# Two joined edits in a two-block kernel: the order of the last weight tiles of the first mixture, and 3 MB of the second mixture's weights loaded during the recurrence

## The diff under test

Four things are changed together.

- First mixture: the down tile of expert 30 is loaded ahead of the up tiles of expert 31, and these two are each loaded in two halves of K (both first halves, then both second halves; the latter count on a semaphore of their own). TensorE does the whole of expert 30 (turn, down, combine) before the up products of expert 31, and waits for the second halves between k = 1 and k = 2. VectorE's order follows. The loops are one turn shorter, and the last experts are written out.
- Recurrence: its operands are laid out anew in the arena (PF, KKn, GG, BON, SG, AA, VTOK, PP, KTOK), the output YY goes to where the mixer's output stands, and the squares to a place of their own (GS).
- Second mixture: half of down tile (0, 0), 1 MB, and up tile 0 of expert 1, 2 MB, are issued during the recurrence; before, the former waited for `step_full` 10, and the latter for the mixer's output. The wait counts for down tiles grow by the additional piece.
- Two semaphores are merged with others (`hid_step`, `zeros_ready`), in code that the compact path does not run.

```diff
-        PF = v3(AR[:, 0:3072], 12)
+        PF = v3(AR[:, 4096:7168], 12)
-        KKn, GG, BON, YY = c3(3072), c3(5376), c3(6144), c3(6912)
+        KKn, GG, BON, GS = c3(7168), c3(0), c3(768), c3(3328)
         MIX = hT
+        YY = MIX[:, 5:8, :]
...
             order = [(0, 0), (0, 1)]
-            for e in range(1, 12):
+            for e in range(1, NE1 - 1):
                 order += [(e, 0), (e, 1), (e - 1, 2)]
+            order += [(NE1 - 2, 2), (NE1 - 1, 0), (NE1 - 1, 1), (NE1 - 1, 2)]
...
+            def up_half(at, part):
+                e, kind = order[at]
+                h = slice(2 * part, 2 * part + 2)
+                src = A[("exp_w1", "exp_w3")[kind]][e].rearrange("(p h k) n -> p h k n", h=2, k=4)
+                dst = tile_at1(at, (8, 512)).rearrange("p (h k) n -> p h k n", h=2)
+                sp.dma_start(dst[:, :, h], src[:, :, h]).then_inc(
+                    S("last_halves_loaded") if part else loaded[(N1 + ring1(at)) % RING], 16)
...
+            for at in (3 * NE1 - 3, 3 * NE1 - 2):
+                given_back(at - RING)
+                up_half(at, 0)
+            for at in (3 * NE1 - 3, 3 * NE1 - 2):
+                up_half(at, 1)
+            given_back(3 * NE1 - 1 - RING)
+            tile1(*order[3 * NE1 - 1], 3 * NE1 - 1)
...
             down_tile(0, 1)
+            sp.wait_ge(S("mixer_inputs"), 4)
+            down_tile(0, 0, slice(0, 2))
+            sp.wait_ge(S("prep_ready"), 8)
+            up_tile(1, 0, 4)
             sp.wait_ge(S("step_full"), 2 * NC4 + 2)
-            down_tile(0, 0)
+            down_tile(0, 0, slice(2, 4))
             tile_read(sp, N2 + 1 - RING)
...
             sp.wait_ge(S("mix_ready"), 2)
             sp.wait_ge(S("strips_added"), 4)
-            up_tile(1, 0, 4)
             for m in range(1, 4):
                 tile_read(sp, N2 + 2 + m - RING)
                 up_tile(1, m, 4 + m)
...
                 for k in range(4):
+                    if pos == 3 * NE1 - 3 and k == 2:
+                        pe.wait_ge(S("last_halves_loaded"), 32)
...
-                for m in range(4):
-                    expert(NE1 - 12, 8 + m, 23 + 3 * m, m == 3)
+                for m in range(3):
+                    expert(0, NE1 - 4 + m, 3 * NE1 - 13 + 3 * m)
+                turn_compact(0, NE1 - 2)
+                pe.wait_ge(S("xe1_ready"), NE1)
+                down_compact(0, NE1 - 2, 3 * NE1 - 4)
+                combine(0, NE1 - 2)
+                up_compact(0, NE1 - 1, 3 * NE1 - 3)
                 turn_compact(0, NE1 - 1)
...
-                        pe.wait_ge(down_loaded[0], turn * 48 + (48 * (e // 4) + (48, 0, 64, 80)[e % 4]))
+                        pe.wait_ge(down_loaded[0], turn * 48 + (48 * (e // 4) + (64, 0, 80, 96)[e % 4]))
...
-                for at in range(NE1 - 4, NE1):
+                for at in range(NE1 - 4, NE1 - 1):
                     hidden1(0, at)
                     gained(0, at - 1)
-                    if at < NE1 - 1:
-                        picked(0, at + 1)
+                    picked(0, at + 1)
+                gained(0, NE1 - 2)
+                hidden1(0, NE1 - 1)
                 gained(0, NE1 - 1)
```

More of the change, by code:

```diff
@@ L505, in build @@
         CU = ring[:, wide:wide + 3 * 288].rearrange("p (a b) -> p a b", a=3)
-        PF = v3(AR[:, 0:3072], 12)
+        PF = v3(AR[:, 4096:7168], 12)
         R_, K_, V_ = PF[:, 0:3], PF[:, 3:6], PF[:, 6:9]
-        KKn, GG, BON, YY = c3(3072), c3(5376), c3(6144), c3(6912)
+        KKn, GG, BON, GS = c3(7168), c3(0), c3(768), c3(3328)
         MIX = hT
+        YY = MIX[:, 5:8, :]
         CV = MIX[:, 2:5, :]
-        SG = [c3(3840), ring[:, wide + 1242:wide + 2010].rearrange("p (a b) -> p a b", a=3)]
-        AA = [c3(4608), PF[:, 9:12]]
+        SG = [c3(2304), ring[:, wide + 1242:wide + 2010].rearrange("p (a b) -> p a b", a=3)]
+        AA = [c3(3072), PF[:, 9:12]]
         KKs = c3(17792)
         TMc = AR[:, 18560:18816]
-        VTOK = v3(AR[:, 7680:8448], TT)
+        VTOK = v3(AR[:, 1536:2304], TT)
         late4, late5 = ((N2 - 1 + k) % RING * TILE for k in (2, 3))
@@ L526, in build @@
         RHS = [v3(AR[:, 11136:11904], HEADS6), v3(ring[:, late5 + 2688:late5 + 3456], HEADS6)]
-        PP = [v3(AR[:, o:o + 576], HEADS6) for o in (14208, 15552)]
+        PP = [v3(AR[:, o:o + 576], HEADS6) for o in (14464, 15808)]
         PTOK, PR_ = [a[:, :, 0:64] for a in PP], [a[:, :, 64:96] for a in PP]
-        KTOK = [AR[:, 14784:15168], AR[:, 15168:15552]]
+        KTOK = [AR[:, 15040:15424], AR[:, 15424:15808]]
         WU = [v3(ring[:, late4 + 768 * d:late4 + 768 * d + 768], HEADS6) for d in range(2)]
@@ L540, in build @@
         router_roots = []
-        part = AR[:, 4096:5120]
+        part = AR[:, 2304:3328]
         PAIRS = (((0, 0), (1, 1)), ((0, 1), (1, 0)))
@@ L696, in _ @@
                 tile1(*order[at], at)
-            with sp.Fori(0, NE1 // 4 - 2) as i:
+            with sp.Fori(0, NE1 // 4 - 3) as i:
                 for at in range(23, 35):
@@ L701, in _ @@
                     tile1(i * 4 + e, kind, at)
-            sp.wait_ge(S("up_full"), 4 * (NE1 - 1))
-            tile1(NE1 - 1, 2, 3 * NE1 - 1)
+            def up_half(at, part):
[5 more added lines that the diff above has]
+                    S("last_halves_loaded") if part else loaded[(N1 + ring1(at)) % RING], 16)
+            for at in range(3 * NE1 - 13, 3 * NE1 - 3):
+                given_back(at - RING)
+                tile1(*order[at], at)
+            for at in (3 * NE1 - 3, 3 * NE1 - 2):
+                given_back(at - RING)
+                up_half(at, 0)
[3 more added lines that the diff above has]
+            tile1(*order[3 * NE1 - 1], 3 * NE1 - 1)
             for n in range(R2, N2):
@@ L711, in up_tile, with down_tile @@
                 sp.dma_start(up_slots[k], src).then_inc(up_loaded[k // 2], 16)
-            def down_tile(e, m):
+            def down_tile(e, m, rows=slice(0, 4)):
                 src = pxk(A["w_e_down_2"][e][m * 512:(m + 1) * 512, :])
-                sp.dma_start(down_slots[m], src).then_inc(down_loaded[m], 16)
+                sp.dma_start(down_slots[m][:, rows, :], src[:, rows, :]).then_inc(down_loaded[m], 16)
             def third_tile(e):
@@ L2047, in up @@
                     arrived1(turn, pos + m)
+                if pos == 3 * NE1 - 3:
+                    pe.wait_ge(S("last_halves_loaded"), 32)
                 for f in range(4):
@@ L2119, in combine, with expert @@
                     ins.then_inc(S(("first_done", "down_done")[t]), 1)
-            def expert(turn, at, pos, last=False):
+            def expert(turn, at, pos):
                 pe.wait_ge(S("xe1_ready"), turn + (at + 1))
@@ L2125, in expert @@
                 turn_compact(turn, at - 1)
-                if not last:
-                    pick(turn, at + 1)
+                pick(turn, at + 1)
                 down_compact(turn, at - 1, pos + 2)
-                if not last:
-                    place_rows(turn, at + 1)
+                place_rows(turn, at + 1)
                 combine(turn, at - 1)
@@ L2176, in all_experts @@
                     down(0, 2 + m, 10 + 3 * m)
-                with pe.Fori(0, NE1 // 4 - 2) as i:
+                with pe.Fori(0, NE1 // 4 - 3) as i:
                     for m in range(4):
@@ L2180, in all_experts @@
                         down(i * 4, 7 + m, 25 + 3 * m)
+                for m in range(3):
+                    up(0, NE1 - 4 + m, 3 * NE1 - 13 + 3 * m)
+                    down(0, NE1 - 5 + m, 3 * NE1 - 11 + 3 * m)
+                down(0, NE1 - 2, 3 * NE1 - 4)
+                up(0, NE1 - 1, 3 * NE1 - 3)
                 down(0, NE1 - 1, 3 * NE1 - 1)
@@ L2205, in _ @@
                     is_out(pe, max(q for q in range(turn[0]) if q % BANKS == b))
-                pe.wait_ge(S("zeros_ready"), 1)
+                pe.wait_ge(S("comb_ready"), 2)
                 for b in range(4, 8):
@@ L2540, in variance @@
                 for c in range(3):
-                    ins = mm(bank(j)[:, 2 * c:2 * c + 2], c3(3072)[:, c, t * P:(t + 1) * P], msk("bone")[:, 0:P:64])
+                    ins = mm(bank(j)[:, 2 * c:2 * c + 2], GS[:, c, t * P:(t + 1) * P], msk("bone")[:, 0:P:64])
                 fills(ins, j)
@@ L3180, in hidden @@
                         dve.wait_ge(S("down_done"), turn + at)
-                    tt(hid[:, f, :], silu[:, f, :], wb, ALU.mult).then_inc(S("hid_step"), 1)
-                    dve.wait_ge(S("hid_step"), turn * 4 + (4 * at + f + 1))
+                    tt(hid[:, f, :], silu[:, f, :], wb, ALU.mult).then_inc(S("part_ready"), 1)
+                    dve.wait_ge(S("part_ready"), turn * 4 + (4 * at + f + 1))
                     tt(hid[:, f, :], hid[:, f, :], ps[:, f * 512 + 256:f * 512 + 512], ALU.mult)\
@@ L3220, in _ @@
                         picked(i * 4, 5 + at)
-                for at in range(NE1 - 4, NE1):
+                for at in range(NE1 - 4, NE1 - 1):
                     hidden1(0, at)
                     gained(0, at - 1)
```

(8 more changed lines are left out.)

## What the kernel has to compute

```python
# end of the first block: two of 32 experts for each token
y = (silu(xb @ w1[e]) * (xb @ w3[e])) @ w2[e]
x = layer_norm(ALPHA * x + (1 + g2) * moe(h)) * ln2_g + ln2_b

# second block
p = rms_norm(x) @ w_in
q, pc, pr = split(p)
o = concat(memory_cross_attention(q, mem), conformer_conv(pc), rwkv7_bidirectional(pr))
x = x + o @ w_out
# expert_choice_ffn: each of 16 experts takes its 32 best tokens
aff = softmax(h @ w_router)
gates, idx = top_k(swapaxes(aff, 1, 2), 32)
hid = silu(xe @ w_gate[e]) * (xe @ w_up[e])
ye = (hid @ w_down[e]) * gates
x = rms_norm(x + scatter_add(ye, idx)) * final_norm_g

# inside rwkv7_bidirectional, once in each direction
sa = einsum('bhij,bhj->bhi', state, -kk_t)
state = state * w_t + sa * (kk_t * a_t) + v_t * k_t
y_t = einsum('bhij,bhj->bhi', state, r_t)
```

## The kernel as it stood

| | before |
|---|---|
| median of 3 | 1609.81 us (1609.62 to 1610.70) |
| profiled execution, its own time | 1612.11 us |
| its span in the trace | 1610.2 us |
| PE, DVE, ACT, POOL busy | 81%, 28%, 17%, 9% |
| granted TensorE clock, mean | 0.918 |
| chain that ended last | PE 51%, DMA 42%, DVE 2%, issue 2% |
| DMA rate in the first mixture | 428 to 429 GB/s |
| DMA rate in the second mixture | 427 to 429 GB/s |

### One profiled run, no edit

The page is one execution under the profiler, slowest core; times in us unless marked ns, Lnnn a source line. Parts: engine busy times, 40 slices in busy tenths (PEclk is TensorE's granted clock), DMA queues, the critical chain, the costliest instruction groups (busy, mean ns, idle before and its releaser), DMA issues.

```text
span 1610.2 us, 27042 instructions
## 1 busy us (share of the span) xinstructions
PE 1310.3 (81%) x11646; PEld 733.9 (46%) x11646; DVE 458.3 (28%) x972; ACT 281.6 (17%) x629; POOL 137.3 (9%) x291
## 2 busy tenths in 40 slices
PE   5999999999999878778877699888895656666665
PEld 4755887778553323222322288677531212221221
DVE  1346246431553222222222334653500000000001
ACT  0201224640121111011110213341211101101000
POOL 4000013000000000000000005122200000000000
PEclk9999999999999989989998899998998888878888
DMA  9899665225379999999999690310999999999997
GB/s 345 294 389 340 179 243 183 71 91 184 143 310 414 429 428 428 429 428 429 428 429 427 273 340 17 103 50 12 420 370 427 427 428 429 429 428 429 427 428 293
DMA packets 87670, 513.98 MB, mean 319 GB/s; under 512 B 9577, under 2 KB 13978, under 8 KB 62754
## 3 DMA queue, kind: packets, MB, share of 16 engines
q1 hardware_dynamic: 83490, 502.84, 77.2%
q0 software_dynamic: 3424, 9.27, 1.7%
q10 hardware_dynamic: 672, 0.65, 0.1%
HBM read 507.84 MB, written 3.15 MB: 317 GB/s over the span
## 4 chain that ended last, share of the span: by engine, by line
PE 51%; DMA 42%; DVE 2%; issue 2%; ACT 1%; SPq 1%; POOL 0%; DVEq 0%; ACTq 0%
PE ps L1542 40%; DMA ring<-in_exp_w 19%; DMA arena<-in_w_e_down 17%; DMA ring<-in_w_e_up 5%; PE ps L2345 4%; PE ps L1639 2%; DMA ring<-in_w_in 1%; PE ps L1842 1%; PE ps L2117 1%; PE ps L1793 0%; SPq L660 0%; PE ps L1789 0%; DVE stats L2770 0%; PE ps L2358 0%; PE ps L1594 0%
## 5 line engine op out<-in xcount | busy, mean ns | idle before, releaser
L1542 PE MATMUL ps<-ring,arena 128*32 128x512 f32 (+4 forms) x1844 | 266.2, 649 | 102.7 <-DMA ring<-in_exp_w 87.0
L1542 PE MATMUL ps<-ring,hTs 128*32 128x512 f32 (+2 forms) x992 | 218.6, 646 | 45.1 <-DMA ring<-in_w_e_up 26.2
L1542 PE MATMUL ps<-hTs,ring 128*128 128x256 f32 (+1 forms) x992 | 215.6, 382 | 0.0
L1542 PEld LDWEIGHTS ps<-ring,arena 128*32 128x32 f32 (+1 forms) x1844 | 80.7, 127 | 268.0 <-issue 184.6
L1542 PEld LDWEIGHTS ps<-hTs,ring 128*128 128x128 f32 (+1 forms) x992 | 182.8, 188 | 29.8 <-issue 5.0
L1542 PEld LDWEIGHTS ps<-ring,hTs 128*32 128x32 f32 (+1 forms) x992 | 76.9, 138 | 157.3 <-issue 99.7
L1542 PE MATMUL ps<-arena,vv 128*32 128x512 f32 (+1 forms) x464 | 75.1, 770 | 87.3 <-DMA arena<-in_w_e_down 82.9
L3192 DVE COPY hTs<-ps 64x512 f32<-64x512 f32 x32 | 22.2, 693 | 260.6 <-PE ps L1542 260.6
L1542 PE MATMUL ps<-arena,hTs 128*32 128x512 f32 x480 | 95.5, 635 | 0.0
L1258 ACT COPY arena<-ps 128x512 f32<-128x512 f32 x32 | 18.8, 586 | 389.8 <-PE ps L2095 389.8
L1542 PEld LDWEIGHTS ps<-arena,vv 128*32 128x32 f32 (+1 forms) x464 | 15.3, 129 | 132.3 <-DMA arena<-in_w_e_down 91.2
(11 more groups left out here) (483 smaller groups left out, 1488.5 us busy)
## 6 DMA issues: line engine op xcount, KB each, us to landing
ring<-in_exp_w SPq DMA_DIRECT2D x91, 2048.0 KB, 22.0
arena<-in_w_e_down SPq DMA_DIRECT2D x27, 2048.0 KB, 26.5
ring<-in_w_e_gate SPq DMA_DIRECT2D x24, 2048.0 KB, 31.3
ring<-in_w_e_up SPq DMA_DIRECT2D x24, 2048.0 KB, 38.6
ring<-in_w_in SPq DMA_DIRECT2D x22, 2048.0 KB, 13.7
ring<-in_ada_w SPq DMA_DIRECT2D x12, 2048.0 KB, 15.7
arena<-in_w_e_up SPq DMA_DIRECT2D x8, 2048.0 KB, 35.0
arena<-in_w_e_gate SPq DMA_DIRECT2D x8, 2048.0 KB, 35.0
```

The source lines that it names most:

```text
L1542: return nc.tensor.matmul(o, lhsT, rhs, start=start, stop=stop)
```

## A guess before measuring

It took the first mixture as bound by weight streaming plus a serial expert tail, the second by its 192 MB of weights; tail -3.6 us, second edit nothing: 1609.8 - 3.6 = 1606.2 us, between 1603.4 and 1609.4.

## On the chip

The kernel needs nearly the same time, 0.28% more.

| | before | changed |
|---|---|---|
| median, 10 runs each | 1609.71 us | 1614.51 us |
| lowest and highest | 1606.16, 1611.66 | 1609.99, 1616.08 |
| ratio to before, 95% interval | 1 | 1.0028 (1.0017 to 1.0040) |
| span of the profiled execution | 1610.2 us | 1613.0 us |
| mean granted clock | 0.918 | 0.907 |

The changed kernel is 0.28% slower: 4.8 us in the medians, 2.8 us between the two profiled spans. The forecast was 1606.2 us.

A forecast was written before the change was run, and what follows sets the result against it.

The forecast's parts named there:

- 3.6 us less: Whole kernel: the gain taken off 1609.8 us to reach 1606.2 us, all from the first mixture's shorter tail.
- the 3 MB are moved into idle DMA time and cost nothing: Recurrence: 3 MB, 7.3 us of transfers, move to where the queue idles; no cost was put in the sum.
- the second edit gives nothing: Second mixture: queue already dry before the first refill, no buffer added, so early loads give only a longer idle stretch.
- the new end saves 3.3 to 4.2 us: First mixture's end: shorter tail after the last up half, ending at 915.4 to 916.3 instead of 919.6 us.
- The landing of the last up half: First mixture's end: last up half taken to land at 905.3 us, with all loads in by about 907.8.
- 2.6 us from the copy's 0.69: First mixture's tail: copy out of PSUM, add, SiLU and product before the last expert's turn, about 2.6 us.
- half clock for the up products only: First mixture's tail: half of the up products behind the last half take 2.0 to 2.9 us; then 5.5 us remain.
- The strongest way to the other side: First mixture's end and recurrence: halves land near 909, half clock keeps the tail's end, loads slow the recurrence: 1610 us.

The follow-up runs named there:

- copy within HBM: Against the kernel with all 3 MB issued late: adds a 1 MB HBM-to-HBM copy at the half tile's time; 1614.26 us, 1.0038 of the kernel before.

## Review

### Why the prediction was wrong

**The measured outcome.** The changed kernel took 1614.51 us against 1609.71, ratio 1.0028, where 3.6 us less were forecast. It has two roots, of about the same size as far as the intervals can tell. First, a 1 MB transfer that the change issues in the middle of the recurrence holds back TensorE's instruction fetch, and TensorE stops for 2 us. The three kernels with a 1 MB transfer at that time measured 1.0028, 1.0030 and 1.0038 of the kernel before; the three without it, but with the same new end of the first mixture, 1.0013, 1.0014 and 1.0018. Issuing the 1 MB late and nothing else took the ratio from 1.0028 (1.0017 to 1.0040) to 1.0014 (1.0003 to 1.0024); these two intervals overlap, and the traces decide what the transfer does. (A kernel with the new order and whole last tiles measured 1.0031 without the transfer; its recurrence took 97.8 us, as short as before, and its first mixture ended late, as told below.) Second, the new end of the first mixture gains nothing: alone, with its written-out loop turn, it measured 1.0013 (1.0004 to 1.0022), where I had put in 3.6 us less.

**The step "the 3 MB are moved into idle DMA time and cost nothing" failed.** That the queue idles there was right. But instructions come through the same DMA engines, on a queue of their own (66 packets, 1.08 MB in the profile of either kernel), and in the recurrence, with hundreds of matmuls of 32 to 64 rows, TensorE works through its program fast. The instruction packets of 16,384 bytes, read from the trace of each run, are in the table (us from the span's start). "Done" counts the matmuls and weight loads that TensorE had begun since the recurrence's first matmul when the fetch started. "New end alone" and "new order, whole tiles" leave the recurrence and its loads as before, "loop turn written out" keeps the old order too; the other changed rows have the new end and the new layout.

```
                        transfer of 1 MB    fetch ahead   fetch    apart  done  TensorE stops  recurrence
changed kernel          1058.0 to 1061.8    1050.00       1061.32  11.3   2650  1.99           103.7
2 MB up tile late       1058.6 to 1062.5    1050.67       1061.90  11.2   2642  2.03           102.4
copy within HBM         1060.9 to 1064.4    1053.44       1064.24  10.8   2650  2.42           101.3
before                  none                1052.88       1061.71   8.8   2461  none            98.4
new end alone           none                1050.35       1059.43   9.1   2462  none            98.2
1 MB half tile late     none                1050.98       1059.61   8.6   2417  none            98.0
all 3 MB late           none                1050.77       1059.24   8.5   2434  none            99.4
new order, whole tiles  none                1054.77       1063.47   8.7   2418  none            97.8
loop turn written out   none                1050.09       1058.14   8.1   2415  none            97.5
```

In the six kernels without the transfer the fetch starts when TensorE has begun 2415 to 2462 instructions. In the three with it TensorE reached these counts while the transfer was on its way (at 1058.7 to 1059.0 us in the changed kernel), but the fetch came only 2.2 to 3.0 us later, in the transfer's last 0.6 us or less, after 2642 to 2650 instructions. In all three TensorE then stops for 2.0 to 2.4 us at the same instruction, after 2650. That a copy that touches no SBUF does the same shows that the operands' memory is not what is shared; the DMA engines are what all three transfers and the fetch have in common, and HBM was not separated from them. Behind the stop the granted clock fell to 0.50, the level of 1.2 GHz, in the changed kernel from 1065 to 1071 us, where it stayed at 1.00 (2.4 GHz) in the six without the transfer. The trace has no time at which the fetch was asked for; that it waited behind the transfer is read from these times and counts. The distance of two fetches alone would not show it: in the recurrence's second direction fetches lie 11.0 to 11.7 us apart in all seven kernels with the new order, with no transfer on its way.

The Trainium skill, "Advanced Engine Details and Errata", section "ISA Cache", states that a line of the instruction cache is 16 KB, 256 instructions. The packets of 16,384 bytes agree, and so do the stops of TensorE in the recurrence, which lie 255 to 257 of its matmuls and weight loads apart (after 439, 694 and 951 in the changed kernel). The Trainium skill, "DMA: Bandwidth & Descriptors", section "Queues, rings and completion order", states that each DMA engine goes round its queues and drains a whole packet, typically about 9 to 17 descriptors, from one before it switches. The trace agrees as far as it goes: the 1 MB transfer is 144 records, 9 for each of 16 engines, and a fetch that has to let such a packet finish would come at the transfer's end, as it did three times; that the nine records are one packet is not shown.

**Not every transfer there is harmful.** The 2 MB up tile was on its way from 1077.7 to 1084.0 us in the changed kernel. Issued late it saved nothing (1.0030 against 1.0028), and issued early without the half tile it cost nothing (recurrence 98.0 us). In the latter kernel the fetch of that stretch started at 1078.24, just ahead of the transfer (1078.59). In the changed kernel it did not: it came at 1083.61, in the transfer's last 0.5 us, after 3771 instructions where the eight other kernels have 3667 to 3669, so about 2.2 us late. TensorE was not stopped there at once; its next stop took 2.42 us, against 1.0 to 1.9 in the others. So the 2 MB held a fetch back too, where it was less urgent.

**In the traces 1 MB costs 3 to 6 us, in the times about 2.** (Recurrences of 101.3 to 103.7 us against 97.5 to 99.4, 98.2 in the mean.) The ten times of the changed kernel lie in two groups, three at 1610.0 to 1610.9 and seven at 1614.2 to 1616.1. That the fall of the clock behind the stop is there in some executions only would fit, but it was not shown, and the mean granted clocks do not speak for it: 0.911 to 0.913 in the three, 0.907 to 0.916 in the seven.

**The step "the second edit gives nothing" was right as to the gain.** No buffer was added, so that what is left after the first refill is the same. The queue was dry for 2.6 us ahead of the refill before (1173.0 to 1175.6 us) and for 4.2 us after (1173.3 to 1177.5 us).

**The step "the new end saves 3.3 to 4.2 us" was mis-sized: it saves nothing that can be measured.** The landing of the last up half (forecast 905.3, trace 905.25) was right, and the rest of the chain behind it is indeed shorter. What was missing:

- From the up products to the turn I took 2.6 us from the copy's 0.69. Measured were 2.95 us (0.70 + 0.69 + 0.64 + 0.69 and the gaps), and TensorE had nothing else to do meanwhile. Before, it filled this time with the expert ahead.
- Behind this wait TensorE's clock is at half (in the changed kernel TensorE is busy for 1.92 of the 5 us from 905, and the granted clock is 0.67 from 910 to 915). In all six traces of the new end with halves the down products behind it ran for 3.3 to 3.7 us instead of 1.97, and in four of the six the eight matmuls of the combine for 3.8 us instead of 1.99. With the old order both ran at full clock at the end, since TensorE had been busy with the expert ahead; half clock lay on the last up products there (granted 0.50 from 900 to 905 us in the kernel before). I had counted half clock for the up products only.
- One pair of traces hid it. The first mixture's end in the trace before came 2.3 us later than in the changed one. Counted from the point at which each execution had moved 289.6 MB in all (3.4 MB ahead of the stream's end), the next block's first matmul came 28.0 and 26.4 us later with the old end, and 25.9, 26.3, 27.8, 27.9, 28.1 and 29.3 us later with the new one: 27.2 and 27.6 in the mean. The two lowest of the six are the two in which the combine ran at full clock, and the changed kernel's is one of them. The last up tile, 4.7 us later in the queue, uses up what the shorter chain gives: behind its landing 25.7 and 26.3 us before, 20.2 to 22.4 us with the new end.

With whole tiles in the new order the kernel measured 1.0031 (1.0017 to 1.0045), with halves 1.0013 (1.0004 to 1.0022): the halves seem to pay back part of what the order costs, but the intervals overlap. With whole tiles the next block's first matmul came 32.5 us behind the 289.6 MB point: all of the last expert's up products, 6.59 us partly at half clock, stand behind the last up tile.

**What stays open.** The new end alone is slower than before (1.0013), not just the same. With the loops' last turn written out and the order as before, the kernel measured 1.0015 (1.0003 to 1.0027), though its median was only 0.9 us over: the changed program text may be part or all of it. By what path, no trace showed: the recurrence was as long as before (97.5 us). So how the loss at the first mixture's end divides between order, half clock and text is argued from single traces and not shown.

**The strongest way to the other side.** It named two things, halves that land near 909 us and meet half clock, and loads that slow the recurrence a little, 1610 us in all. The loss in the recurrence came, and larger: 3 to 6 us in the traces. The end of the first mixture gained nothing, as this way had it, but by another path: the halves landed at 905.25, the up products behind them ran at full clock (1.97 us), and half clock met the down products and the combine. I had given slower a chance of 0.07 only, and the price in the recurrence had no row behind it.

### What to carry to other kernels

Idle DMA engines are not free time where an engine runs through its program quickly: a transfer of 1 MB in one piece among small matmuls held the next instructions back and stopped TensorE for 2 us, while 2 MB a little later, where the next fetch was ahead of it or not urgent, cost nothing that was measured; so look at the instruction packets of the stretch before loads are put there. A reorder that leaves TensorE one expert's dependent chain with nothing else to run is to be priced at half clock too: here the down products took 3.3 to 3.7 us instead of 1.97. And before a gain of 2 us is read off two traces, both need a common mark in the stream that bounds them, since the profiled execution can lie 2.4 us off its kernel's median.

### What was not expected of the hardware

- The instruction fetch beside a 1 MB transfer came 2.2 to 3.0 us late in three kernels of three, with the transfer into SBUF and within HBM alike.
- TensorE stops in the recurrence without the new transfer too: in all nine traces three times in each direction, at about the same instructions and mostly with no wait named, 9.2 to 11.3 us in all. In the kernel before it is 9.9 us, and one of the six stops has a transfer beside it. That the stops lie 255 to 257 matmuls and weight loads apart points to the instruction fetch. No kernel here tried to save this time.
- Whether the 2 MB transfer that the kernel before already has in its recurrence (1045.8 to 1052.7 us) holds a fetch back is open. Fetches stand at 1045.89 and 1052.88, 7.0 us apart, but in the other direction, with nothing on its way, two lie 6.7 us apart as well (1095.23 and 1101.88). No run left that transfer out.
- Writing out one turn of a loop, with the order of all work unchanged, measured 1.0015 (1.0003 to 1.0027).
